# State space readouts of one token tile: four state tiles over four column groups in place of two over two

### What does this kernel compute?

```python
def s5_ssm(u, a_re, a_im, log_dt, b_re, b_im, c_re, c_im, d, glu_w, glu_b):
    uf = u.reshape(B, L, 32, 16)                     # 32 groups of 16 channels
    ...
    bu_r = einsum('blgp,gnp->blgn', uf, bbar_r)      # 64 complex states of each group
    bu_i = einsum('blgp,gnp->blgn', uf, bbar_i)
    _, _, s_r, s_i = associative_scan(combine, (a_r, a_i, bu_r, bu_i), axis=1)
    y = (einsum('blgn,gpn->blgp', s_r, c_re) - einsum('blgn,gpn->blgp', s_i, c_im)
         + d * uf)
    z = gelu(y.reshape(B, L, 512))
    return z * sigmoid(z @ glu_w + glu_b)
```

### What was edited?

For tile 0 a readout now takes four state tiles, the whole of one `y[a]`, and goes over the four column groups in turn inside each of the four products. It stands in the program where every second readout stood. The products have eight buffers: four more lie in the room that the expert scores use later. The diagonal matmul of `y[1]` moves ahead of the first readout. Tile 1 is as before.

```diff
-    g4 = lambda j: t.g4[T][j % 4]
+    g4 = lambda j: t.g4[T][j % len(t.g4[T])]
+    each = (4, 2)[T]
...
             if r == 0:
                 if a >= 2:
                     t.pe.wait_ge(*geld.at(a - 1))
-                t.pe.matmul(y[a], t.diagd[:, a, :], t.uT[:, a, c0 + off:c0 + W], start=a < 2, stop=False,
-                            skip_group_check=True)
-            t.pe.wait_ge(*back.at(j + 2))
+                for b in ((0, 1) if a == 0 else () if a == 1 else (a,)) if T == 0 else (a,):
+                    t.pe.matmul(y[b], t.diagd[:, b, :], t.uT[:, b, c0 + off:c0 + W], start=b < 2, stop=False,
+                                skip_group_check=True)
+            t.pe.wait_ge(*back.at(j + each))
             for n, (x, c) in enumerate(((0, t.cpr), (1, t.cni), (2, t.cni), (3, t.cnr))):
-                for i in range(2):
+                for i in range(each):
                     ins = t.pe.matmul(y[a][32 * (r + i):32 * (r + i) + 32, :], c[:, j + i, :], g4(j + i)[:, x, :],
                                       start=False, stop=n == 3, skip_group_check=True)
...
-            if j >= 3 and j % 2:
-                out(j - 3)
+            if j > each and j % each == 1:
+                out(j - each - 1)
...
-            if j >= 4:
-                t.dve.wait_ge(*read.at(j // 2 - 1))
+            if j >= len(t.g4[T]):
+                t.dve.wait_ge(*read.at((j - len(t.g4[T])) // each + 1))
...
-                t.act.wait_ge(*read.at(2 * a + 2))
+                t.act.wait_ge(*read.at(4 // each * (a + 1)))
...
+    g4c = Room(t.nc, t.S_at, t.HN_at).sb("g4c", [P, 4, 4, P])
...
-    t.g4 = [[g40[:, i] for i in range(4)], [x[:, i] for x in (g4a, g4b) for i in range(2)]]
+    t.g4 = [[x[:, i] for x in (g40, g4c) for i in range(4)], [x[:, i] for x in (g4a, g4b) for i in range(2)]]
```

### What did one profiled run look like?

One profiled execution on the slowest core, in us unless ns is written; L12 is line 12 of the kernel. 1 busy time (PEld: TensorE's weight loads), 2 busy tenths in 40 slices (PEclk: granted clock), 3 DMA queues, 4 the chain that ended last, 5 costly groups with the idle time before them and its releaser, 6 DMA issues.

```text
span 1135.4 us, 14098 instructions
## 1 busy us (share of the span) xinstructions
PE 938.2 (83%) x4718; PEld 409.2 (36%) x4718; DVE 732.4 (65%) x2001; ACT 514.8 (45%) x1394; POOL 304.9 (27%) x298
## 2 busy tenths in 40 slices
PE   5989886786777789566899949988967899999998
PEld 4665432231222233221233323222433234554564
DVE  6885868699999677367655575764757733342354
ACT  5433255453443553334647543646666622412232
POOL 0000243435445444234332223322225410000000
PEclk9999898777887889877799969999988799999999
DMA  8127899999999999999999998999999987637530
GB/s 308 37 105 293 336 342 421 399 406 421 421 386 395 421 419 422 428 420 418 399 427 429 423 402 345 427 418 423 425 422 359 403 328 295 235 139 292 224 149 20
DMA packets 51881, 391.17 MB, mean 345 GB/s; under 512 B 5808, under 2 KB 10544, under 8 KB 11616
## 3 DMA queue, kind: packets, MB, share of 16 engines
q0 software_dynamic: 37536, 270.91, 58.1%
q1 hardware_dynamic: 13696, 118.63, 26.2%
q10 hardware_dynamic: 576, 0.72, 0.2%
HBM read 389.19 MB, written 1.05 MB: 344 GB/s over the span
## 4 chain that ended last, share of the span: by engine, by line
PE 36%; DVE 19%; DMA 14%; ACT 8%; issue 2%; POOL 0%; DVEq 0%; ACTq 0%
PE bank L1843 16%; DMA expert_rows<-in_peer_uv,peer_idx 14%; PE bank L1503 8%; DVE expert_rows L1451 8%; PE bank L2116 2%; ACT L1573 2%; PE bank L2075 1%; PE bank L1714 1%; PE bank L1750 1%; PE bank L1199 1%; ACT L1484 1%; ACT b_s L2200 1%; DVE r L1013 1%; PE bank L2091 1%; ACT peer_diag L1489 1%
## 5 line engine op out<-in xcount | busy, mean ns | idle before, releaser
L1519 POOL DMA_INDIRECT expert_rows<-in_peer_uv,peer_idx x256 | 291.7, 1139 | 518.4 <-PE bank L1503 468.8
L1503 PE MATMUL bank<-expert_rows,peer_diag 64*64 64x512 f32 x2048 | 324.6, 720 | 120.9 <-ACT peer_diag L1489 120.0
L1451 DVE CUSTOM_DVE_ANT_0 expert_rows<-expert_rows,HN 128x1024 f32<-128x1024 f32 x256 | 309.4, 1221 | 98.3 <-DMA expert_rows<-in_peer_uv,peer_idx 96.9
L1843 PE MATMUL bank<-w_ring,b_xt 128*128 128x512 f32 (+1 forms) x576 | 276.0, 606 | 3.3 <-DVE b_xt L1644 3.3
L1484 ACT ACTIVATE peer_dots<-peer_dots 128x1 f32<-128x1 f32 x256 | 51.5, 201 | 313.3 <-DVE peer_dots L1451 312.9
L1503 PEld LDWEIGHTS bank<-expert_rows,peer_diag 64*64 64x64 f32 x2048 | 62.5, 149 | 292.3 <-ACT peer_diag L1489 221.7
L1843 PEld LDWEIGHTS bank<-w_ring,b_xt 128*128 128x128 f32 x576 | 100.4, 192 | 135.5 <-issue 127.8
L1489 ACT ACTIVATE peer_diag<-peer_eyes,peer_dots 128x64 f32<-128x64 f32 x256 | 89.0, 348 | 12.4 <-PE bank L1503 4.0
L1485 ACT ACTIVATE peer_dots<-peer_dots,peer_ex 128x1 f32<-128x1 f32 x256 | 75.4, 295 | 8.3
L1573 ACT ACT_TABLE_LOAD x51 | 65.4, 1283 | 21.2 <-DMA cols<-in_cols 5.7
L1199 PE MATMUL bank<-w_ring,xt 128*128 128x512 f32 (+1 forms) x160 | 64.4, 549 | 5.1 <-DMA w_ring<-in_w_query 5.1
(11 more groups left out here) (407 smaller groups left out, 1134.1 us busy)
## 6 DMA issues: line engine op xcount, KB each, us to landing
w_ring<-in_w_in_e SPq DMA_DIRECT2D x16, 2048.0 KB, 10.3
w_ring<-in_w_in_o SPq DMA_DIRECT2D x14, 2048.0 KB, 10.2
w_ring<-in_w_query SPq DMA_DIRECT2D x6, 2048.0 KB, 8.5
w_ring<-in_w_out_e SPq DMA_DIRECT2D x4, 2048.0 KB, 9.9
w_ring<-in_w_out_o SPq DMA_DIRECT2D x4, 2048.0 KB, 11.8
w_ring<-in_w_in SPq DMA_DIRECT2D x2, 2048.0 KB, 15.3
w_ring<-in_w_out SPq DMA_DIRECT2D x2, 2048.0 KB, 7.9
expert_rows<-in_peer_uv,peer_idx POOLq DMA_INDIRECT x256, 11.5
```

Of the source, the lines that this page charges most:

```text
L1451: t.dve.tensor_tensor_reduce(u, u, t.HN[:, it // PH, :], 1.0, 0.0, ALU.mult, ALU.add, self.dots[:, it, k:k + 1]).then_inc(*self.dotted.add())
L1503: ins = t.pe.matmul(t.PS[2 * T + r][HALF * c:HALF * (c + 1), :], self.diag[tokens, n % self.RD, :], self.slot(n)[tokens, D + c * 512:D + ( ...
L1519: t.pool.indirect_dma_start(self.slot(n), None, t.dram["peer_uv"], bass.IndirectOffsetOnAxis(ap=self.idx[:, it, k:k + 1], axis=0)).then_in ...
L1843: ins = t.pe.matmul(pa[:, 0:n], L.xt[:, k, :], t.w.at(i, k, 0, n), start=k == 0, stop=k == KT - 1)
```

### What were the times without the change?

| | before |
|---|---|
| median of 3 runs | 1142.31 us (1133.74 to 1145.39) |
| profiled execution | 1137.29 us, span 1135.4 us |
| TensorE busy in the span | 938.2 us (83%) |
| VectorE busy | 732.4 us (65%) |
| 26 to 40 us: TensorE, VectorE busy | 11.06, 13.53 of 14.00 us |
| 40 to 66 us: TensorE, VectorE busy | 24.90, 20.25 of 26.00 us |
| 66 to 95 us: TensorE, VectorE busy | 26.72, 24.02 of 29.00 us |
| granted clock, each of the three | 1.00 |

### Did it help?

The kernel now needs 0.76% more time.

The kernel became slower: 1146.89 us against 1139.73 (median of 11 runs each), a ratio of 1.0076 with a 95% interval of 1.0059 to 1.0094. The prediction had 1140.5 us.

A forecast was written before the change was run, and what follows sets the result against it. Tile 0's state space chain on VectorE was taken to set the pace, with TensorE in its way at a few points. Terms 1.7 - 0.4 - 0.1 gave about 1.2 us earlier; it predicted 1140.5 us, range 1134 to 1147.

The forecast's parts named there:

- the readout of four state tiles (a turn) takes 1.1 to 1.3 us: Tile 0's readouts on TensorE: sixteen matmuls of 128 columns over four column groups, estimated at 1.1 to 1.3 us.
- TensorE loses some 3.8 us of work: Tile 0's readouts: eight pairs at 1.07 us become four turns at about 1.2, mostly where TensorE was waiting anyway.
- the query projection, with the first readout put behind it, ends about 3 us earlier: TensorE in tile 0: the projection starts about 3 us earlier and ends near 42.4 us instead of 45.3.
- VectorE's chain gains 1.7 from it: VectorE's 1.87 us wait for the squares of the query projection goes, and the chain behind gains about 1.7 us.
- the longer third turn adds about 0.4 us: Third readout, four tiles and a diagonal product ahead of a drive: VectorE's 1.94 us wait grows about 0.4 us.
- the last turn costs 0 to 0.2 us more: Last readout, between the last state tile and the Gelu: 0 to 0.2 us longer than a pair.
- the gathers of expert rows carry a shift of the first one through: After the first gather at 119.39 us, gathers run at the memory's rate; the end comes about as much earlier.
- its sum: Tile 0's last Gelu and the first gather: 1.7 - 0.4 - 0.1, about 1.2 us earlier.
- The way to a slower time that was named: Four groups don't overlap, a turn takes 2.1 us, third and last readouts delay the chain; some 2 us later, near 1144.

### Why was the prediction wrong?

The change was forecast to bring the last Gelu of tile 0, and with it the end, about 1.2 us forward; the kernel became slower, 1146.89 us against 1139.73.

The main cause: TensorE ran at half its clock in three short stretches of tile 0's mixer, behind places where it now sat idle. The readouts of state tiles that the change moves and shortens had kept TensorE busy in places where it waits for VectorE. Without them it sat idle for 2.00 us ahead of the drive (the input product) of state tile 4, for 2.51 ahead of that of state tile 8, and in shorter pieces from 74 to 80 us. Behind each of the first two, and among the pieces at 77 us, the granted clock fell to 0.50; before the change it was 1.00 from 26 to 96 us. The last six matmuls of the query projection then took 7.11 us instead of 5.42, and the three slow stretches cost 1.69, 1.64 and 2.28 us, 5.61 together. Shown by filling the gaps: with 24 unused matmuls added to the changed kernel the clock stayed at 1.00, and the ratio to the kernel before was 0.9998 [0.9974, 1.0021] instead of 1.0076 [1.0059, 1.0094].

Page "TensorE: Matmul & The Clock Gate" of the Trainium skill, section "What's actually happening", says that the array runs at 1.2 or at 2.4 GHz by how busy TensorE has lately been. The trace agrees: 0.50 at 40 to 43, 61 to 63 and 78 to 84 us, with 1.00 around them.

Point by point:

- That the readout of four state tiles (a turn) takes 1.1 to 1.3 us, judged from another group of matmuls over four column groups, was nearly right: 1.08 us, where a pair took 1.07. Page "TensorEngine Tiling (Array Packing)" of the Trainium skill, section "Theoretical Speedup", has up to four times where a dimension is at most 32; here four groups read twice the state tiles of a lone pair in the same time. Two pairs one right behind the other took 1.54 us, so against those the gain was 0.46 us.
- That TensorE loses some 3.8 us of work, most of it "where TensorE was waiting anyway", and that this costs nothing, was the step that failed. The forecast took every duration at full clock, as the profile before showed it, and did not ask what kept the clock there. In its place the runs showed 5.61 us of slower matmuls.
- That the query projection, with the first readout put behind it, ends about 3 us earlier, and that VectorE's chain gains 1.7 from it, was too large even at full clock. Only two of its eight matmuls came forward (34.66 instead of 37.30 us); the other six stand behind the drive of state tile 4, which waits for VectorE. With the gaps filled the projection ended 0.81 us earlier, counted from the same matmul ahead of it, and VectorE's wait for the squares of its output went from 1.87 to 1.05 us and did not vanish. The first turn of four, which now stands right behind the projection with two diagonal products and was priced at nothing, left TensorE 0.35 us ahead; the third left 0.11. The last Gelu came 0.22 us earlier, not 1.2.
- That the longer third turn adds about 0.4 us to VectorE's wait for the drive of state tile 14 had the right direction: 0.23 us more with the gaps filled, 2.17 against 1.94. The 4.45 us of the changed kernel are that and the third slow stretch.
- That the last turn costs 0 to 0.2 us more was slightly off: from the end of VectorE's last product to the Gelu it took 1.20 us with the gaps filled, before 1.32, so 0.12 less.
- That the gathers of expert rows carry a shift of the first one through was right: 5.6 us at the first and at the last.
- The forecast of 1140.5 us does not follow from its sum: 1.2 us off the median it started from, 1142.31, is 1141.1. That the measured 1146.89 still lies in the stated range of 1134 to 1147 is owed to the width of the range; the forecast named no way for the clock to fall.
- The way to a slower time that was named, four groups that do not overlap, a turn of 2.1 us and an end near 1144, did not happen. With the changed kernel's turns read two groups at a time a turn took 1.54 us, as the second pair still overlapped the first; no run made a turn of 2.1.

Left open: the median rose by about 7 us and the ratio's interval begins at 1.0059 (6.7 us), while 5.4 us of delay are seen at the last Gelu. In the two profiled executions 1.3 us more appear behind the last gather. No run looked for their cause. The third fall of the clock, 2.28 of the 5.61 us, is also explained only in part: filling all the gaps removed it, but so did turns of two groups, which left the first two gaps open; and with only the second gap filled the clock fell at about 74 us, ahead of the third emptied place, behind waits of 0.54 and 0.37 us that the kernel before has there too, at a clock of 1.00.

### What carries over to other kernels?

Work taken out of a TensorE wait need not be free: it may be what holds the clock. Where a change empties or joins TensorE's gaps, do not take the granted clock of the profile before as given: price the matmuls behind the gap at half the clock as a rival (here 5.61 us against a forecast gain of 1.2). A forecast that moves work forward has to follow each engine's program order one instruction further: what came forward here was a quarter of the query projection, and the next drive held the rest.

### What did the runs show of the hardware that was not expected?

The clock did not fall for every gap of that size: before, TensorE waited 2.30 us for the first pair's products and the clock stayed at 1.00; after, it fell behind waits of 0.67 and 2.00 us with 1.95 us of work between them, and behind one of 2.51. Nor was one sequence always followed by the same clock: from 57 to 74 us the kernels with all gaps and with only the second gap filled ran the same instructions with the same waits on TensorE, and at 74 us the clock stayed at 1.00 in the first and fell to 0.50 in the second. Matmuls whose results nobody reads held the clock in the places that they filled, and cost nothing measurable where TensorE waits: 0.9998 of the time before, with 24 of them.
